# Moving the second third of the modulation weights from the filter stage into the projection

## What was changed

The eight parts of the second third are multiplied in the projection: three before item 18, three before item 19, two before item 20. Their rows are copied by ScalarE at item 20, turned by TensorE before that item's third slice, and given their bias by VectorE at item 21. Their buffers lie in other memory, and their first loads wait for the last forward sums. In the filter stage eight parts are left, all in the MLP; the loads of the first forward constants are issued after part 7 and no longer after part 8, and the loads of x follow as soon as the ring is free.

```diff
...
@@ -383,6 +383,8 @@
         y_hi = late.sb("y_hi", [P, 2 * DH], F32R)
         y_lo = late.sb("y_lo", [P, 2 * DH], F32R)
         y_raw = late.sb("y_raw", [P, 2 * DH])
+        middle_rows = nc.alloc_sbuf_tensor_at("middle_rows", [P, AW], F32, offset=nc.sbuf_base - (3 * 4 * 2 * DH + 4 * UNIT // 2))
+        middle = nc.alloc_sbuf_tensor_at("ada_middle", [P, ADA_RING, UNIT], F32, offset=nc.sbuf_base)
         even = late.sb("even", [P, CH, DH])
         conv_p = late.sb("conv_p", [P, DH])
         value = late.sb("value", [P, T])
@@ -603,6 +605,12 @@
             parts[20 + g, 2] = ("back", g)
 
         ada_parts = {2: (0, 1, 2), 3: (3, 4, 5), 4: (6, 7)}
+        middle_parts = {18: (0, 1, 2), 19: (3, 4, 5), 20: (6, 7)}
+
+        def middle_loaded(k):
+
+            i = k % ADA_RING
+            return ada_in[i], 16 * (len(range(i, KD, ADA_RING)) + k // ADA_RING + 1)
         hv_items = [n for n in range(len(items)) if kind(n) == "hv"]
         x0_items = [n for n in range(len(items)) if kind(n) == "x0"]
         assert hv_items == [4, 5, 6, 7] and kind(20) == "tokens" and kind(19) == "k"
@@ -667,6 +675,15 @@
                 if k >= ADA_RING:
                     sp.wait_ge(ada_done, k - ADA_RING + 1)
                 sp.dma_start(ada[:, k % ADA_RING, :], io["ada_w"][0, P * k:P * k + P, 2 * UNIT:3 * UNIT])\
+                  .then_inc(ada_in[k % ADA_RING], 16)
+
+            def load_middle(k):
+
+                if k >= ADA_RING:
+                    sp.wait_ge(ada_done, KD + k - ADA_RING + 1)
+                else:
+                    sp.wait_ge(sums_done, 9)
+                sp.dma_start(middle[:, k % ADA_RING, :], io["ada_w"][0, P * k:P * k + P, UNIT:2 * UNIT])\
                   .then_inc(ada_in[k % ADA_RING], 16)
 
             for i in range(2):
@@ -830,6 +847,8 @@
                 if n == 10:
                     store_spectrum(-1)
                     load_spectrum(0)
+                for k in middle_parts.get(n + 1, ()):
+                    load_middle(k)
                 if n == 17:
                     store_spectrum(3)
                     load_inverse(0)
@@ -898,8 +917,9 @@
                     wait_lo(pool, CHUNKS - 1)
                     pool.wait_ge(sums_done, 9)
                     nc.gpsimd.memset(gates_by_token, 0.0).then_inc(by_token_clear, 1)
+                    nc.gpsimd.memset(middle_rows[:], 0.0).then_inc(ada_clear, 1)
                 if n == 20:
-                    pool.wait_ge(sums_done, 9)
+                    pool.wait_ge(ada_done, 2 * KD)
                     nc.gpsimd.memset(small[:], 0.0).then_inc(rows_clear, 1)
                 if kind(n) == "k":
                     pool.wait_ge(silued, count(n, "q", "k"))
@@ -964,6 +984,24 @@
                     for b in range(4):
                         last = nc.tensor.transpose(ps[:, 7, b * P:(b + 1) * P], ada_rows[:, b * P:(b + 1) * P], mem["ident"][:])
                     last.then_inc(ada_turned, 1)
+
+            def middle_modulation(n):
+
+                for k in middle_parts.get(n, ()):
+                    pe.wait_ge(*middle_loaded(k))
+                    if k == 0:
+                        pe.wait_ge(read, 9)
+                    for side in range(SIDES):
+                        last = nc.tensor.matmul(ps[32 * side:32 * side + 2, 7, :], conditions(mem)[:, k, :],
+                                                middle[:, k % ADA_RING, side * AW:(side + 1) * AW], start=(k == 0), stop=(k == KD - 1))
+                    last.then_inc(ada_done, 1)
+
+            def turn_middle():
+
+                pe.wait_ge(ada_copied, 2 * SIDES)
+                for b in range(4):
+                    last = nc.tensor.transpose(ps[:, 7, b * P:(b + 1) * P], middle_rows[:, b * P:(b + 1) * P], mem["ident"][:])
+                last.then_inc(ada_turned, 1)
 
             def turn(c):
                 pe.wait_ge(gated, c + 1)
@@ -1011,7 +1049,9 @@
                 pe.wait_ge(i_lo_done, 1 if g == 0 else 2 if g <= CH else 3)
                 if g == 0:
                     pe.wait_ge(read, 9)
-                elif g >= 2:
+                elif g == 1:
+                    pe.wait_ge(ada_mod, 2)
+                else:
                     if g - 2 <= CH:
                         pe.wait_ge(kept, g - 1)
                     else:
...
@@ -1060,6 +1101,8 @@
                 wh, wl = cols(weight_part("hi", u), width(u)), cols(weight_part("lo", u), width(u))
                 for i in range(3):
                     a = P * (3 * b + i) + (GAP if 3 * b + i == NT - 1 else 0)
+                    if n == 20 and i == 2:
+                        turn_middle()
                     if n == TURN_GATES and i == 2:
                         pe.wait_ge(gate_biased, 2)
                         for j in range(2):
@@ -1183,6 +1226,12 @@
                     for side in range(SIDES):
                         on = slice(32 * side, 32 * side + 2)
                         nc.scalar.activation(ada_rows[on, :], ps[on, 6, :], ACT.Copy).then_inc(ada_copied, 1)
+                if n == 20:
+                    act.wait_ge(ada_done, 2 * KD)
+                    act.wait_ge(ada_clear, 2)
+                    for side in range(SIDES):
+                        on = slice(32 * side, 32 * side + 2)
+                        nc.scalar.activation(middle_rows[on, :], ps[on, 7, :], ACT.Copy).then_inc(ada_copied, 1)
                 act.wait_ge(product_done, n + 1)
                 if n == last_item(u) and u + 2 < len(units):
                     next_unit = u + 2
@@ -1436,10 +1485,22 @@
                     step.do(stt(out=mem["gain_ffn"][:, :, j], in0=mem["mod"][:, 32:40, j], scalar=1.0,
                                 in1=par[:, PA["norm_ffn_w"]:PA["norm_ffn_w"] + 8], op0=ALU.add, op1=ALU.mult))
 
+            def middle_modulation():
+                dve.wait_ge(ada_turned, 2)
+                at_ = slice(16, 2 * 16)
+                out = mem["mod"][:, at_, :].rearrange("p (s b) j -> p s b j", s=SIDES)
+                src = ps[:, 7, :].rearrange("p (b s j) -> p s b j", s=SIDES, j=32)[:, :, :, 0:2]
+                bias = par[:, PA["ada_b"]:PA["ada_b"] + BLOCKS][:, at_].rearrange("p (s b) -> p s b", s=SIDES)
+                for j in range(2):
+                    ins = tt(out[:, :, :, j], src[:, :, :, j], bias, ALU.add)
+                ins.then_inc(ada_mod, 1)
+
             for n in range(len(items)):
                 k = kind(n)
                 if n == 5:
                     last_modulation()
+                if n == 21:
+                    middle_modulation()
                 convolution(n, 0)
                 if k == "tokens":
                     convolution(n, 1)
...
@@ -1600,11 +1661,11 @@
         layer_w = [(io[f"hy_filt_w{i + 1}"][0], i, 33 if i == 0 else 64) for i in range(3)]
         n_rows = len(small) + 5
 
-        sizes = [2, 2, 4] + [1, 1, 1, 1, 1, 1, 1, 1]
+        sizes = [2, 2, 4]
         part_at = [range(sum(sizes[:i]), sum(sizes[:i + 1])) for i in range(len(sizes))]
         assert sum(sizes) == PARTS
         FORWARD_AT = (4, 5)
-        FORWARD_AFTER = 8
+        FORWARD_AFTER = PARTS - 1
 
         def positions_of(j):
 
...
+                    last = nc.tensor.transpose(ps[:, MOD_BANK, b * P:(b + 1) * P], part_rows[:, b * P:(b + 1) * P], mem["ident"][:])
                 last.then_inc(mod_turned, 1)
 
-            def ada_part(p):
-                g, k = p // KD, p % KD
-                pe.wait_ge(ada_in[p % RING], 16 * (p // RING + 1))
+            def ada_part(k):
+                pe.wait_ge(ada_in[k % RING], 16 * (k // RING + 1))
                 for side in range(SIDES):
-                    last = nc.tensor.matmul(ps[32 * side:32 * side + 2, ADA_BANK + g % 2, :], cond[:, k, :],
-                                            ada[:, p % RING, side * AW:(side + 1) * AW], start=(k == 0), stop=(k == KD - 1))
+                    last = nc.tensor.matmul(ps[32 * side:32 * side + 2, ADA_BANK, :], cond[:, k, :],
+                                            ada[:, k % RING, side * AW:(side + 1) * AW], start=(k == 0), stop=(k == KD - 1))
                 last.then_inc(part_done, 1)
 
             def sum_sizes(j):
@@ -1816,33 +1872,26 @@
                 product(nc, [ps[:, 2 * (j % 2) + i, :] for i in range(2)], lambda k: h_hi[on, at_], lambda k: h_lo[on, at_],
                         lambda k, i: w4_hi[on, i, :], lambda k, i: w4_lo[on, i, :], range(1)).then_inc(product_done, 1)
                 if j == TURN_AT:
-                    turn_group(0)
+                    turn_group()
                 if j >= 2:
                     sum_sizes(j - 2)
-                if 1 <= j < NT - 1:
-                    for p in part_at[2 + j]:
-                        ada_part(p)
             pe.wait_ge(tapped, 2 * NT - 2)
             pe.wait_ge(k_lo_done, NT - 1)
             pe.wait_ge(forward_lo, 3)
             spectrum(0)
-            for p in part_at[1 + NT]:
-                ada_part(p)
             sum_sizes(NT - 2)
             pe.wait_ge(tapped, 2 * NT)
```

(51 more changed lines are left out.)

## The computation

```python
mod = silu(c) @ ada_w + ada_b                    # ada_w: 1024 x 6144; for c and for c_ctx
shift_m, scale_m, gate_m, shift_f, scale_f, gate_f = split(mod, 6)
h = rmsnorm(x, norm_mix_w) * (1 + scale_m) + shift_m
proj = h @ w_in
y = concat(hyena(proj[..., :1536]), mlstm(proj[..., 1536:]))
x = x + gate_m * (y @ w_out)
h = rmsnorm(x, norm_ffn_w) * (1 + scale_f) + shift_f
x = x + gate_f * conv_ffn(h)
```

## Where the time went without the edit

| | before |
|---|---|
| median of 3 runs | 1637.15 us |
| profiled execution: its span | 1634.9 us |
| TensorE busy | 1557.1 us, 95% of the span |
| VectorE / ScalarE / GpSimd busy | 982.4 / 490.3 / 473.0 us |
| 25 to 50 us: TensorE busy, granted clock, DMA | 18.11 of 25 us, 0.81, 421 GB/s |
| 350 to 400 us: TensorE busy, granted clock, DMA | 50.00 of 50 us, 1.00, 154 GB/s |
| ada_w loads of the filter stage | 16 of 1 MB, 9.2 us each to landing |

### Its profile

One profiled execution on the slowest core, in us unless ns is written; L12 is line 12 of the kernel. 1 busy time (PEld: TensorE's weight loads), 2 busy tenths in 40 slices (PEclk: granted clock), 3 DMA queues, 4 the chain that ended last, 5 costly groups with the idle time before them and its releaser, 6 DMA issues.

```text
span 1634.9 us, 22924 instructions
## 1 busy us (share of the span) xinstructions
PE 1557.1 (95%) x9583; PEld 1434.9 (88%) x9583; DVE 982.4 (60%) x1368; ACT 490.3 (30%) x698; POOL 473.0 (29%) x213
## 2 busy tenths in 40 slices
PE   5889999999899798999899999999999999999996
PEld 1477899999899798999799999999999999999995
DVE  5656134787225347424888638855882786388835
ACT  2574123222432356434423102211221122022203
POOL 1665113111311187054322213222232222132210
PEclk9899999999999999999999999999999999999998
DMA  9753423433545695500111011110110111101102
GB/s 349 291 203 132 159 70 131 170 125 132 175 129 192 194 317 183 168 26 26 41 38 50 28 52 39 40 52 26 52 52 26 52 40 38 52 32 47 52 13 116
DMA packets 111193, 168.10 MB, mean 103 GB/s; under 512 B 6379, under 2 KB 88435, under 8 KB 105971
## 3 DMA queue, kind: packets, MB, share of 16 engines
q1 hardware_dynamic: 109039, 164.24, 29.0%
q10 hardware_dynamic: 2052, 2.40, 0.4%
HBM read 135.35 MB, written 31.27 MB: 102 GB/s over the span
## 4 chain that ended last, share of the span: by engine, by line
PE 56%; DVE 3%; ACT 1%; issue 0%; POOL 0%; ACTq 0%; DVEq 0%
PE psum L231 18%; PE psum L233 18%; PE psum L235 18%; DVE mlp_acc_a L3128 1%; DVE tail_scan_h L3008 1%; PE psum L3232 0%; PE psum L3392 0%; DVE mlp_h_lo L3014 0%; DVE w_raw L3197 0%; DVE mlp_h_lo L3002 0%; DVE mlp_acc_a L3197 0%; DVE tail_x L3152 0%; DVE mlp_h_lo L3059 0%; ACT tail_x L2905 0%; PE psum L3263 0%
## 5 line engine op out<-in xcount | busy, mean ns | idle before, releaser
L231 PE MATMUL psum<-mlp_h_hi,w_hi 128*128 128x384 f32 (+2 forms) x1248 | 305.1, 340 | 6.2 <-DVE mlp_acc_a L3128 3.5
L233 PE MATMUL psum<-mlp_h_lo,w_hi 128*128 128x384 f32 (+2 forms) x1248 | 301.4, 337 | 0.0
L235 PE MATMUL psum<-mlp_h_hi,w_lo 128*128 128x384 f32 (+2 forms) x1248 | 300.9, 336 | 0.0
L3128 DVE SCALAR_TENSOR_TENSOR w_raw<-psum,par,w_raw 128x945 f32<-128x945 f32 (+2 forms) x176 | 214.7, 1220 | 91.6 <-ACT w_raw L2949 87.9
L3128 DVE SCALAR_TENSOR_TENSOR mlp_acc_a<-psum,par,mlp_acc_a 128x945 f32<-128x945 f32 (+2 forms) x176 | 214.5, 1219 | 33.1 <-ACT mlp_acc_a L2949 29.9
L2720 POOL TENSOR_TENSOR w_lo<-w_raw,w_hi 128x2048 fp32r<-128x2048 f32 x32 | 148.2, 4630 | 288.3 <-ACT w_hi L2714 288.3
L231 PEld LDWEIGHTS psum<-mlp_h_hi,w_hi 128*128 128x128 f32 x1248 | 205.7, 189 | 25.3 <-issue 6.3
L233 PEld LDWEIGHTS psum<-mlp_h_lo,w_hi 128*128 128x128 f32 x1248 | 206.4, 189 | 15.3
L235 PEld LDWEIGHTS psum<-mlp_h_hi,w_lo 128*128 128x128 f32 x1248 | 206.2, 189 | 15.3
L3152 DVE SCALAR_TENSOR_TENSOR tail_x<-psum,mod,tail_x 128x384 f32<-128x384 f32 (+1 forms) x192 | 94.8, 515 | 128.3 <-PE psum L235 128.1
L231 PE MATMUL psum<-tail_g_hi,w_hi 128*128 128x384 f32 x480 | 160.3, 334 | 0.0
(11 more groups left out here) (383 smaller groups left out, 2499.6 us busy)
## 6 DMA issues: line engine op xcount, KB each, us to landing
w_raw<-ffn_w_up SPq DMA_DIRECT2D x22, 1024.0 KB, 4.9
filt_ada<-ada_w SPq DMA_DIRECT2D x16, 1024.0 KB, 9.2
w_raw<-w_in SPq DMA_DIRECT2D x13, 1024.0 KB, 5.7
w_raw<-ffn_w_down SPq DMA_DIRECT2D x11, 1024.0 KB, 4.9
scan_rows_spread<-scratch_scan_rows SPq DMA_DIRECT2D x18, 512.0 KB, 5.5
rownorm_ada<-ada_w SPq DMA_DIRECT2D x8, 1024.0 KB, 6.5
rownorm_x<-x_sample SPq DMA_DIRECT2D x8, 512.0 KB, 5.3
scratch_kt<-kt_spec SPq DMA_DIRECT2D x4, 1024.0 KB, 3.8
```

Of the source, the lines that this page charges most:

```text
L231: ins = nc.tensor.matmul(out, wh, x_hi(k, i), start=begin, stop=False)
L233: ins = nc.tensor.matmul(out, wh, x_lo(k, i), start=False, stop=False)
L235: ins = nc.tensor.matmul(out, wl, x_hi(k, i), start=False, stop=end)
L3128: ins = stt(out=out, in0=image(up_at)[:, r0 + dy:r1 + dy, c0 + dx:c1 + dx], scalar=weight(i, loc, t), in1=out, op0=ALU.mult, op1=ALU.add)
```

## Measured

New time over old: 1.0113, so slower.

| | before | changed |
|---|---|---|
| median | 1636.49 us (4 runs, 1634.94 to 1637.42) | 1654.62 us (4 runs, 1653.68 to 1656.0) |
| profiled span | 1634.9 us | 1652.7 us |
| TensorE busy | 1557.1 us | 1562.1 us |
| ratio | | 1.0113, 95% interval 1.01 to 1.0126 |

A forecast was written before the change was run, and what follows sets the result against it. The prediction took TensorE as full in the projection and GpSimd as limiting the filter loop's step to about 2.7 us. From 1637.15 us it subtracted 5 and added 6.5, giving 1638.6; predicted 1638.5 us, range 1634 to 1642.5.

The forecast's parts named there:

- in the projection a moved part costs its product, 0.9 us, six of them 5.5 us, and a microsecond for handovers: Projection, items 18 and 19: TensorE is full, so six moved parts cost 5.5 us, plus a microsecond for handovers.
- The projection's 6.5 us: Projection: total time added, 5.5 us for six paid parts plus a microsecond for handovers.
- the last two parts and the four transposes vanish in TensorE's wait for y_lo: Between item 19 and the back transform: their 2.5 us should vanish in TensorE's 4.9 us wait for y_lo.
- the filter stage gives 5 us: Filter stage: 4 us saved from first decay wait to spectrum start, 1 us more for the part at 76.10.
- The decay tile: Before the filter loop: VectorE waits for it until 45.82; with eight 1 MB loads gone, some 2 us sooner.
- The tile loop: Filter stage: TensorE's step of 3.54 us can only fall to about 2.7 us, because GpSimd also works each tile.
- this risk: Filter stage: the clock had been at half speed, and a thinner TensorE stream may leave it there longer; no size.
- the microsecond for the part that stood between the first two spectra: After the filter loop: removing the part at 76.10 saves 1 us.
- The rival that was named: Loop at GpSimd's pace at once, clock holds: 9 us saved in front, 5 come back, 1633 us; faster given 0.15.

## Review

### Why the prediction was wrong

**The main cause: loads issued late, not work moved.** The changed kernel took 1654.62 us against 1636.49 because TensorE waited 13.1 us for the moved weights, 11.6 us of it before the parts 3 to 5. SyncE issues its transfers in the order of its program. The buffers of these parts were free by 401.7 us, and the loads went out at 416.40, behind two stores and a load of w_in that waited for other engines (the first of them 14.0 us for VectorE). With nothing changed but the place of these three loads, directly behind the first three, the kernel took 1638.47 us, and 1642.0 us when measured again (ratios to before 1.0018 and 1.0033); moved ahead of the w_in load alone, they cut the wait before the fourth part from 9.06 to 1.95 us, with 1650.98 us.

**The step that failed: in the projection a moved part costs its product, 0.9 us, six of them 5.5 us, and a microsecond for handovers.** The forecast priced the products and put the wait for their loads at nothing; it did not place the new loads among SyncE's other instructions. From the load of k_prompt to the scan stage's first load of scan rows the changed kernel took 176.1 us (405.34 to 581.42), the kernel before 157.7 us (405.65 to 563.37): 18.4 us more, where 6.5 us were forecast. With the three loads early it took 163.7 us, 6.0 us more, and 163.1 us in the repeated measurement. So the missing term is the 12.4 us of late issue: 10.9 us less waiting for the weights, and 1.6 us less for the parts 3 to 5, which ran in part at half clock behind the long wait.

**The projection's 6.5 us: right in size once the loads are in time, but partly by luck.** With the loads early 2.2 us of waiting for the weights of the parts 1 and 2 remained, which the forecast had not named. Against it stood a gain that it had not named either. In the kernel before, TensorE's clock was at half speed for a while behind its wait of 4.9 us for y_lo (granted 0.69 over 445 to 450 us and 0.63 over the next 5); with the loads early it was 1.00 in both. What each of the two is worth was not measured by itself.

**That the last two parts and the four transposes vanish in TensorE's wait for y_lo: right.** That wait of 4.9 us is gone, and in its place stand the two parts (1.9 us), a wait of 1.6 us for the copied rows, the transposes and 0.3 us for VectorE's bias.

**That the filter stage gives 5 us: wrong, in size.** With the second third left out everywhere, so that only the filter stage is changed, the ratio to before was 1.0005 (0.999 to 1.002), which allows at most 1.6 us. The two traces show four terms that were mis-sized. The decay tile, which VectorE waits for, came sooner as forecast, 44.58 against 45.82 us, but by 1.2 us, not 2. The tile loop, forecast to fall from 3.54 to about 2.7 us a step, did so (56.73 to 59.42) for two or three steps only: until about 54 us TensorE was at half clock (1.2 GHz), with a step of 4.7 us (42.81 to 47.48); over 42 to 54 us the granted clock was 0.63 before and 0.50 after. The prediction named this risk and gave it no price. The loop's end is bound to VectorE: its 3.39 us split of the forward constants began 1.0 us sooner than before (62.17 against 63.14), and the first spectrum 1.0 us sooner. And the microsecond for the part that stood between the first two spectra did not come: from the first spectrum to the load of k_prompt the changed kernel took 334.7 us and the kernel before 334.0, with a granted clock of 0.72 against 0.86 over 66 to 78 us and 0.76 against 0.86 over 100 to 125 us.

The clock goes with the parts in the loop in every profile: over 42 to 54 us it was 0.50, 0.50, 0.50, 0.50 and 0.54 in the five kernels without them, and 0.63, 0.77 and 0.79 in the three with them. The Trainium skill, in TensorE: Matmul & The Clock Gate, section What's actually happening, says that the default state is throttled and that activity releases the throttle. The traces agree on the direction.

**The rival that was named lay on the wrong side of the result.** It was a faster kernel, 1633 us. A late load, by which a full TensorE is made idle, was not among the rivals. And that the kernel with the loads early took 1638.47 us, the number forecast for the changed kernel (1638.5), is luck: the filter stage gave no 5 us to set against the projection's 6, and measured again it took 1642.0.

**What stays open.** How much the filter half gives is known only roughly. With the moved parts in the projection and all sixteen left in the filter stage too, the kernel took 1661.07 us, 6 us more than the changed kernel; with the loads early the same exchange of filter stages made 1.8 us by the medians. Worked out from the ratios and their intervals, an estimate, the three comparisons give -0.8 us (-3.3 to 1.6), 6.5 us (1.3 to 11.7) and 3.3 us (-0.1 to 6.6); they meet near 1.5 us. Why the second is so large was not settled. In its profile 4.1 us had been lost before the first spectrum, against the kernel before with the same program in front, and behind the long wait all three parts ran at half clock (1.89 us each, where the changed kernel has 1.89, 1.47 and 1.04). Each is one execution. Why executions of one program differ by up to 4 us before the first spectrum stays open too.

### What to carry over

A transfer has two prices, its own time and its turn: when work moves to another place, write down where its loads stand in the issuing engine's program, what each instruction ahead of them waits for, and when the buffer came free. Here 15 us between free buffer and issue made an 18 us loss out of a move that costs 6 us in the projection with the loads in time. And work removed from a loop is worth only what the slowest other engine leaves, less what a thinner stream costs TensorE in clock. Last, where one program's executions differ by 4 us at the point that is read, a gain of 1 us is not read from two traces; it takes repeated runs.

### What was not expected of the hardware

A short idle stretch cost more than itself: after the 9.06 us wait, the next part took 1.89 us where a part at full clock takes 1.04, and over 414 to 431 us of the changed kernel the granted clock was 0.70. Eight parts of 1 MB less in the queue left DMA at 94 GB/s over 42 to 54 us where it had been 362 GB/s, and the first spectrum came only 1.0 us sooner: but for the decay tile, the transfers there were not what the stage waited for. And the same filter program, in two executions, had a granted clock of 0.96 and of 0.50 over 54 to 66 us, with the first spectrum at 70.63 and at 74.69 us.
